# Gate and branch work of the merge stage placed in the end of the joint decode of a hybrid decoder layer

## The chip, the cores and the metric

The kernel runs on one core of a Trainium2 chip. The metric is the device time of one execution, in microseconds (us), and the median of several executions is compared. One profiled execution stands behind every row of the trace; its clock of TensorE is the granted one, 1.00 meaning the full level of 2.4 GHz and 0.50 the lower level of 1.2 GHz.

Engines are called as in the profile: PE is TensorE (PEld its weight loads), DVE is VectorE, ACT is ScalarE, POOL is GpSimd and SP is SyncE. DMA queue q0 holds the transfers that POOL issues, q1 those that SP issues.

## What is computed

One layer of a decoder with two token mixers, for a prompt of 256 rows and for 8 sequences of 4 new rows each (32 sample rows) that attend to 2048 cached rows. So 288 token rows go through each weight matrix.

```python
D_MODEL = 1024; SEQ = 256; DEC_BATCH = 8; DEC_SEQ = 4; PAST_LEN = 2048
NSA_HEADS = 8; FOX_HEADS = 8; HEAD_DIM = 64; D_FF = 3 * D_MODEL
# Layer:  h = x + W_out( sig(gA) * W_oA(NSA(xn)) + sig(gB) * W_oB(FoX(xn)) )
#         y = h + W_down( gelu(causal_dwconv3(RMSNorm(h) W_up)) * (RMSNorm(h) W_gate) )
def merge_branches(x, o_cmp, o_sel, o_win, ng, o_fox, ga, gb, p):
    B, T = x.shape[:2]
    o_a = ng[..., 0:1] * o_cmp + ng[..., 1:2] * o_sel + ng[..., 2:3] * o_win
    ya = jnp.einsum('bte,ed->btd', o_a.reshape(B, T, D_QA), p['w_o_a'])
    yb = jnp.einsum('bte,ed->btd', o_fox.reshape(B, T, D_FOX), p['w_o_b'])
    return x + jnp.einsum('bte,ed->btd', ga * ya + gb * yb, p['w_out'])
```

The gate columns gA and gB are 2048 columns of the input projection; they depend on the normalised tokens alone, not on the attention. The cached rows of FoX and of the selected branch of NSA are fetched through a page table.

## The kernel before

The stages follow one another with all engines meeting between them: tokens, projection, heads, prompt attention, compression, **decode** (the attention of the sample rows over the caches), **merge** (gates, output projections, W_out) and ffn. Every f32 operand of a large product is split in a high and a low part, the high one by ACT (`split_high`, L232) and the low one by DVE (`split_low`, L237), and `product` (L244 to L246) is three matmuls.

**Decode** (`stage_decode`) goes through two halves of four sequences. Its order is written by hand in `decode_steps`, as a list of steps that every engine walks through and of which each does its own share; L1233 to L1237 are its last part. `decode_order` puts the transposes (`turn`) of a step ahead of the products of the step before. A step `vals(1, i)` multiplies one block of cached FoX values (L1586), `nsa_vals(1, b)` the selected NSA values of one sequence (L1552 and L1555, into one bank of PSUM that DVE copies to `nsa_slot_sums` at L1804 and reports in `nacc_taken`; the products of b wait for the copy of b-1), `fold` adds up slots, `merge` and `out` finish a branch. Cached rows arrive in a ring of `DEC_RING` = 7 slots of 1.05 MB, 84 items in all. POOL gathers them (L1286) as soon as a slot's last product is done, 4 of them already in the compression stage; the four items of the window caches are loaded by SP (L1395). Transposed keys take turns in three buffers `keys_turned`, and transposes in four banks.

The last loads of decode belong to merge. SP waits for the last keys, for the third set of transposed NSA probabilities and for the landing of `vals(1, 11)`, then issues tile 0 of the gate weights (`load_gates`, L1893 to L1896: two DMAs of 512 KB whose contiguous pieces are 128 f32, 512 bytes), and after all eight copies of `nsa_slot_sums` tile 0 of w_o (`load_wo`, L1902). ACT and DVE split gate tile 0 as their last work of the stage.

**Merge** (`stage_merge`) first transposes the prompt's branch outputs (`oa`, `ob`, L2007, 16 transposes) and splits them, then runs a loop over 8 tiles of 128 columns of D, two in each pass: 48 matmuls of gate products (two gates x 8 k-tiles x 3) and 24 of branch products for a tile. ACT takes the sigmoid, DVE multiplies and adds (L2157 to L2162), and the merged tiles are split for the last product with w_out, whose 8 row blocks are split in high and low meanwhile. After the last tile the products with w_out follow.

Of the kernel before, what the change touches and what calls it, by code (L numbers as in the profile page):

```python
# [15 lines left out]
P = 128  # L16
# [151 lines left out]
class Core:  # L168
# [31 lines left out]

    def constants(self, group, ctx, loaded):

        src = self.d[f"consts_{group}"]
        t = self.sb(f"consts_{group}", [P, src.shape[1]], ctx=ctx)
        at = 0
# [140 lines left out]
def stage_project(c, z, w, w_loaded):  # L346
# [3 lines left out]
    with c.stage() as ctx:  # L350
        wh = [c.sb(f"w_in_high{u}", [P, KD, ZC], F32R, ctx=ctx) for u in range(2)]
        wl = [c.sb(f"w_in_low{u}", [P, KD, ZC], F32R, ctx=ctx) for u in range(2)]
# [517 lines left out]
def stage_compress(c, chunks, z_at):  # L870
# [8 lines left out]
    with c.stage() as ctx:  # L879
# [14 lines left out]
        w1l = c.sb("cmp_w1_low", [P, 2 * CS, CH], F32R, ctx=ctx)  # L894
# [32 lines left out]
        def _(pool):  # L927
# [28 lines left out]
            for n in range(4):  # L956
                pool.wait_ge(turned, NSTEP - 4 if n < 2 else NSTEP)
                gather_decode_rows(c, n)
# [241 lines left out]
DEC_RING = 7  # L1200
# [3 lines left out]
def decode_steps():  # L1204
# [15 lines left out]
    rows = [("rows", "both", 0, 0)]  # L1220
    start = (fox(0, 0) + [("sums", "both", 0, 0)] + fox(0, 1, 2) + rows + fox(0, 3, 4) + new("nsa", 0) + new("fox", 0) + fox(0, 5) + exps("cmp", 0, 0)
# [12 lines left out]
           + nsa(1, 4) + vals(1, 4) + fold("fox", 1, 0) + nsa_probs(1, 0, 1) + vals(1, 5) + exps("sel", 1, 0, 1, 2) + nsa_probs(1, 2) + vals(1, 6) + exps("sel", 1, 3, 4)  # L1234
# [12 lines left out]
def decode_order(steps):  # L1247

    order, pending = [], None
    for step in steps:  # L1250
        if step[0] in ("keys", "probs", "out"):
# [43 lines left out]
def stage_decode(c):  # L1295
# [8 lines left out]
    engine_of = lambda kind, job, i, x: (int(x != 2) if (kind, job) == ("keys", "nsa") else x % 2 if kind == "keys" else 0 if kind == "out" or (job == "fox" and i == 0) else i % 2)  # L1304

    items = [(step, x) for step in steps for x in range({"keys": 4, "probs": 1, "out": 1}.get(step[0], 0))]
    first = {step: t for t, (step, x) in reversed(list(enumerate(items)))}
    engine = [engine_of(step[0], step[1], step[3], x) for step, x in items]
    copies = [engine[:t + 1].count(engine[t]) for t in range(len(items))]
    done = {}  # L1310
# [9 lines left out]
    kbuf = {step: n % 3 for n, step in enumerate(keys)}  # L1320
    with c.stage() as ctx:
        tiles = [x[:, :].rearrange("p (a e) -> p a e", a=4) for x in c.stream]
        kT = [c.at(f"keys_turned{u}", [P, 4, 4 * P], F32, u * 4 * 4 * 4 * P) for u in range(3)]
        FL = c.sb("fox_logits", [P, (SLOTS + 1) * P], ctx=ctx)
        L = {br: c.sb(f"{br}_logits", [P, W[br]], ctx=ctx) for br in W}
        pT = [c.at(f"nsa_probs_turned{u}", [P, 4 * P], F32, (12 + u) * 4 * 4 * P) for u in range(2)]
        turned_probs = lambda i: pT[0][:, :] if i == 2 else pT[1][:, (0, P, 0, 2 * P)[i]:(P, 2 * P, 0, 3 * P)[i]] if i < 4 else L["sel"][:, (i - 4) * 4 * P:(i - 3) * 4 * P]
        acc = [c.at(f"fox_slot_sums{u}", [P, FW], F32, (14 + u) * 4 * FW) for u in range(2)]
# [13 lines left out]
        selx = c.sb("row_mask_and_shift", [P, P], ctx=ctx)  # L1342
# [12 lines left out]
        load_nsa, load_select = c.constants("nsa", ctx, nsa_in), c.constants("select", ctx, select_in)  # L1355
# [12 lines left out]
        bank = lambda t: c.ps[t % 4]  # L1368
# [16 lines left out]
        def _(sp):  # L1385
# [10 lines left out]
            for step in (keys[-1], ("probs", "nsa", 1, 2)):  # L1396
                sp.wait_ge(products, done[step])
            landed(sp, ("vals", "fox", 1, 11))
            load_gates(c, sp, c.gates, c.gates_in, 0)
            sp.wait_ge(nacc_taken, 8)  # L1400
            load_wo(c, sp, c.wo, c.wo_in, 0)

        @block.gpsimd
        def _(pool):
            for n in range(4, len(ring)):
                if window(ring[n]):
                    continue
                if n >= R:
                    release(pool, n - R)
                gather_decode_rows(c, n)  # L1410

        @block.tensor
        def _(pe):
            ident = c.k("ident")

            def free_bank(t):
                if t >= 4:
                    pe.wait_ge(copied[engine[t - 4]], copies[t - 4])
# [39 lines left out]
            def turn_out(step):  # L1458
# [6 lines left out]
                ins.then_inc(turned, 1)  # L1465

# [126 lines left out]
            for act, step in order:  # L1593
                kind, job, half, i = step
                if act == "turn":
                    if kind == "keys":
                        turn_keys(step)
                    elif kind == "out":
                        turn_out(step)
                    elif job == "fox":  # L1600
# [15 lines left out]
                elif kind == "sums":  # L1616
                    sums().then_inc(products, 1)

        def take_turned(eng, step, e, copy):

            kind, job, half, i = step
            if kind == "keys":
                n = keys.index(step)
                for x in range(4):
# [4 lines left out]
                    if n >= 3:  # L1629
                        eng.wait_ge(products, done[keys[n - 3]])  # L1630
# [18 lines left out]
        def _(act):  # L1649
# [15 lines left out]
            for what, step in order:  # L1665
                kind, job, half, i = step
                if what == "turn":
# [3 lines left out]
            act.wait_ge(c.gates_in, 32)  # L1671
# [3 lines left out]
        def _(dve):  # L1675
# [178 lines left out]
            for act, step in order:  # L1854
                kind, job, half, i = step
                if act == "turn":
                    if kind == "out":
                        take_out(step)
                    else:
# [29 lines left out]
            dve.wait_ge(c.merge_high, 1)  # L1889
            split_low(nc, c.gates_low[:, :, :, :], c.gates[:, :, :, :], c.gates_high[:, :, :, :]).then_inc(c.merge_low, 1)  # L1890
# [14 lines left out]
def stage_merge(c, h, hTh, hTl, ffn):  # L1905
# [8 lines left out]
    with c.stage() as ctx:  # L1914
# [9 lines left out]
        oh = c.sb("branch_out_high", [P, 2, 4, NTOK], F32R, ctx=ctx)  # L1924
        ol = c.sb("branch_out_low", [P, 2, 4, NTOK], F32R, ctx=ctx)
# [21 lines left out]
        wt_free = [4 * KD - 4, 4 * KD - 4, 4 * KD - 4, 4 * KD - 2, 4 * KD - 2, 4 * KD, 4 * KD, 4 * KD]  # L1947
# [633 lines left out]
```

## Time and profile before

| what | us |
|---|---|
| median of 3 runs | 976.39 (976.25 to 977.01) |
| the profiled execution | 969.93 |
| its span, first to last instruction | 967.9 |
| mean granted clock in it | 0.958 |
| decode, by the loads of its constants and the first instruction of PE in merge | 364.21 to 596.29 |
| merge up to the first product with w_out | 596.29 to 679.73 |

Over the span the profile gives PE 867.2 us busy of 967.9, DVE 531.2, ACT 367.1 and POOL 152.2. In a row of windows the two numbers behind an engine's busy time and count are the granted clock and the DMA share, the mean busy share of the 16 DMA engines; of a timeline row the square brackets give the idle time before it and what ended it. Shares slightly over 1 come from packets that overlap.

### The profile page before, as it was taken

How to read it: one execution, taken by the hardware profiler on the slowest of the kernel's cores; microseconds unless marked ns; L12 is line 12 of the kernel's file. 1: busy time of each engine (PE TensorE's matmuls, PEld its weight loads, DVE VectorE, ACT ScalarE, POOL GpSimd, SP SyncE). 2: the span in 40 equal slices, each digit the busy share in tenths (PEclk: the TensorE clock that was granted, in tenths of full speed). 3: DMA queues.
4: the chain of work that ended last, by engine and by line, in shares of the span. 5: the costliest groups of instructions: out<-in, count | busy, mean ns of one | idle time of the engine just before them, and what ended most of it. 6: DMA issues, size and time to landing. Idle time of an engine off the chain costs nothing. (4 is left out here: it accounts for less than half of the span.)

```text
span 967.9 us, 18265 instructions
## 1 busy us (share of the span) xinstructions
PE 867.2 (90%) x7225; PEld 711.8 (74%) x7225; DVE 531.2 (55%) x982; ACT 367.1 (38%) x657; POOL 152.2 (16%) x255
## 2 busy tenths in 40 slices
PE   2899538979999999999999976999979999999996
PEld 1788337778988987665665533999669989898984
DVE  5544377863343476673465524555556656566654
ACT  2232455544243433363223412434325444344430
POOL 0000303301112103323333330000001101010100
PEclk9899877999999999999999986999979999999999
DMA  6352196017422349989999997968124553465311
GB/s 210 121 166 76 32 286 233 25 52 170 175 94 88 108 156 373 382 307 380 415 419 414 375 417 213 237 166 300 43 70 153 206 182 130 133 204 184 130 43 58
DMA packets 95963, 191.82 MB, mean 198 GB/s; under 512 B 7418, under 2 KB 74778, under 8 KB 83514
## 3 DMA queue, kind: packets, MB, share of 16 engines
q1 hardware_dynamic: 80060, 87.58, 29.4%
q0 software_dynamic: 14544, 102.90, 27.3%
q8 instruction: 45, 0.74, 0.3%
q10 hardware_dynamic: 1296, 0.45, 0.2%
q14 instruction: 18, 0.15, 0.0%
HBM read 187.44 MB, written 7.64 MB: 202 GB/s over the span
## 5 line engine op out<-in xcount | busy, mean ns | idle before, releaser
L244 PE MATMUL banks<-tokens_turned_high,w_gates_high 128*128 128x288 f32 x320 | 96.9, 303 | 3.7 <-PEq L191 2.3
L1429 PEld LDWEIGHTS banks<-consts_base,stream_rows 128*128 128x128 f32 x672 | 74.4, 143 | 33.3 <-issue 27.3
L246 PE MATMUL banks<-tokens_turned_high,w_gates_low 128*128 128x288 f32 x320 | 96.7, 302 | 0.0
L245 PE MATMUL banks<-tokens_turned_low,w_gates_high 128*128 128x288 f32 x320 | 95.4, 298 | 0.0
L1650 ACT ACTIVATE keys_turned<-banks 128x512 f32<-128x512 f32 x94 | 55.1, 596 | 103.8 <-PE banks L1429 103.7
L1429 PE MATMUL banks<-consts_base,stream_rows 128*128 128x128 f32 x672 | 83.8, 278 | 6.9 <-DMA stream_rows<-in_state_win_k 2.2
L995 PE MATMUL banks<-chunks_turned_high,cmp_w_high 64*128 64x256 f32 (+1 forms) x512 | 76.3, 293 | 5.3 <-DVE cmp_w_low L237 2.7
L995 PE MATMUL banks<-chunks_turned_low,cmp_w_high 64*128 64x256 f32 (+1 forms) x512 | 73.1, 280 | 0.0
L995 PE MATMUL banks<-chunks_turned_high,cmp_w_low 64*128 64x256 f32 (+1 forms) x512 | 72.9, 280 | 0.0
L1631 DVE COPY keys_turned<-banks 128x512 f32<-128x512 f32 x74 | 50.4, 690 | 32.8 <-PE banks L1429 30.0
L244 PEld LDWEIGHTS banks<-tokens_turned_high,w_gates_high 128*128 128x128 f32 x320 | 62.2, 194 | 4.9 <-issue 2.7
L245 PEld LDWEIGHTS banks<-tokens_turned_low,w_gates_high 128*128 128x128 f32 x320 | 62.9, 197 | 0.5
L237 DVE TENSOR_TENSOR chunks_turned_low<-banks,chunks_turned_high 128x512 fp32r<-128x512 f32 x64 | 41.1, 684 | 40.1 <-ACT chunks_turned_high L232 40.1
L246 PEld LDWEIGHTS banks<-tokens_turned_high,w_gates_low 128*128 128x128 f32 x320 | 61.9, 193 | 0.0
L232 ACT ACTIVATE chunks_turned_high<-banks 128x512 fp32r<-128x512 f32 x64 | 34.7, 596 | 69.7 <-PE banks L972 69.7
L995 PEld LDWEIGHTS banks<-chunks_turned_high,cmp_w_high 64*128 64x128 f32 x512 | 48.7, 185 | 12.7 <-issue 9.1
L244 PE MATMUL banks<-tokens_turned_high,w_up_gate_high 128*128 128x288 f32 x192 | 57.9, 302 | 0.0
L246 PE MATMUL banks<-tokens_turned_high,w_up_gate_low 128*128 128x288 f32 x192 | 56.9, 296 | 0.0
L245 PE MATMUL banks<-tokens_turned_low,w_up_gate_high 128*128 128x288 f32 x192 | 56.0, 292 | 0.0
L995 PEld LDWEIGHTS banks<-chunks_turned_high,cmp_w_low 64*128 64x128 f32 x512 | 48.8, 186 | 0.0
L995 PEld LDWEIGHTS banks<-chunks_turned_low,cmp_w_high 64*128 64x128 f32 x512 | 48.7, 185 | 0.0
L2422 POOL COPY conv_new_state<-up_turned 128x2 f32 (+1 forms) x24 | 16.7, 694 | 200.6 <-ACT up_turned L2391 200.6
(429 smaller groups left out, 2058.8 us busy)
## 6 DMA issues: line engine op xcount, KB each, us to landing
w_up_gate<-in_w_up SPq DMA_DIRECT2D x12, 1024.0 KB, 7.3
w_up_gate<-in_w_gate SPq DMA_DIRECT2D x12, 1024.0 KB, 9.8
w_down<-in_w_down SPq DMA_DIRECT2D x12, 1024.0 KB, 5.0
w_in_slot<-in_w_in SPq DMA_DIRECT2D x8, 1424.0 KB, 6.2
w_gates<-in_w_in SPq DMA_DIRECT2D x16, 512.0 KB, 5.4
cmp_w<-in_cmp_w_k SPq DMA_DIRECT2D x4, 512.0 KB, 21.2
cmp_w<-in_cmp_w_v SPq DMA_DIRECT2D x4, 512.0 KB, 11.3
stream_rows<-in_state_win_k SPq DMA_DIRECT2D x8, 256.0 KB, 8.7
```

What stands on the lines that cost most here:

```text
L232: return nc.scalar.activation(high, x, ACT.Copy)
L237: return nc.vector.tensor_tensor(low, x, high.bitcast(F32), ALU.subtract)
L244: nc.tensor.matmul(out, lh, rh, start=start, stop=False, **kw)
L245: nc.tensor.matmul(out, lh, rl, start=False, stop=False, **kw)
L246: return nc.tensor.matmul(out, ll, rh, start=False, stop=stop, **kw)
L995: ins = nc.tensor.matmul(c.ps[4 + g][:, 0:w], x[rows, half * CS + 4 * q + i, :], y[k % 2][rows, i, src], start=(q + i + half + part == 0), ...
L1429: ins = nc.tensor.transpose(bank(t)[:, q * P:(q + 1) * P], src, ident)
L1631: copy(kT[kbuf[step]][:, x, :], bank(t)).then_inc(copied[e], 1)
L1650: copy = lambda a, b: nc.scalar.activation(a, b, ACT.Copy)
L2422: nc.gpsimd.tensor_copy(dst[:, :, 0:2], ue[f][:, SEQ:SEQ + 2].unsqueeze(1))
```

## The change

- **Gates in decode.** The gate products of merge tiles 0 and 1 run in decode as four groups of 24 matmuls, `gates(n, x)`, behind `nsa_vals(1, 1)`, `nsa_vals(1, 2)`, `vals(1, 12)` and `vals(1, 13)`. Their weights are split by steps `split(0)`, just ahead of `nsa_vals(1, 0)`, and `split(1)`; `split(2)` is w_o of tile 0. The low part of gates tile 0 overwrites the raw weights in place. Banks 0 to 3 receive the sums, so transposes use two banks from the gates on (`bank_of`, `user_before`).
- **Branch outputs in decode.** The 16 transposes of the prompt's branch outputs and their splits are four steps `branch(0)` to `branch(3)`.
- **Loads.** SP issues gates tile 0 once the products of the last keys are done and `vals(1, 6)` has landed; gates tile 1 after the last transposed probabilities and the landing of `vals(1, 9)`; w_o tile 0 when slot 5 is done with; gates tile 2 after the first two groups. In merge the loads run two gate tiles and one w_o tile ahead.
- **Ring.** 8 slots in place of 7, and six items gathered in the compression stage in place of four; the two `keys_turned` buffers are what remains of three. Buffers move between a shared 16 KB region and the stage's own memory.
- **Merge.** The loop is unrolled. PE's order is branch(n), gates(n + 2); PE, ACT and DVE have no gate or branch work left but that of the six remaining gate tiles and eight branch tiles. The last combination (`combine(7)`) and its high part follow the split of w_out block 3, as before, but the splits of w_out now wait for branch sums where they waited for all sums.

```diff
-DEC_RING = 7
+DEC_RING = 8
@@ decode_steps
-           + nsa_probs(1, 3, 4) + vals(1, 7) + nsa_probs(1, 5, 6) + vals(1, 8) + fold("fox", 1, 1) + nsa_probs(1, 7) + nsa_vals(1, 0) + vals(1, 9) + nsa_vals(1, 1) + vals(1, 10)
-           + nsa_vals(1, 2) + vals(1, 11) + nsa_vals(1, 3) + vals(1, 12) + fold("fox", 1, 2) + fold("nsa", 1, 0) + merge("nsa", 1) + vals(1, 13) + out("nsa", 1) + vals(1, 14, 15)
-           + fold("fox", 1, 3) + merge("fox", 1) + out("fox", 1))
+           + branch(1) + nsa_probs(1, 3, 4) + vals(1, 7) + nsa_probs(1, 5, 6) + branch(2) + vals(1, 8) + fold("fox", 1, 1) + nsa_probs(1, 7) + split(0) + nsa_vals(1, 0) + branch(3) + vals(1, 9)
+           + nsa_vals(1, 1) + gates(0, 0) + vals(1, 10) + nsa_vals(1, 2) + gates(0, 1) + split(1) + vals(1, 11) + nsa_vals(1, 3) + fold("nsa", 1, 0) + merge("nsa", 1)
+           + vals(1, 12) + gates(1, 0) + out("nsa", 1) + fold("fox", 1, 2) + vals(1, 13) + gates(1, 1) + vals(1, 14, 15) + fold("fox", 1, 3) + merge("fox", 1) + split(2) + out("fox", 1))
@@ stage_decode, SP
-            for step in (keys[-1], ("probs", "nsa", 1, 2)):
-                sp.wait_ge(products, done[step])
-            landed(sp, ("vals", "fox", 1, 11))
+            sp.wait_ge(products, done[last_key])
+            landed(sp, ("vals", "fox", 1, 6))
             load_gates(c, sp, c.gates, c.gates_in, 0)
-            sp.wait_ge(nacc_taken, 8)
+            sp.wait_ge(turned, last_turn(("probs", "nsa", 1, 7)))
+            sp.wait_ge(nsa_taken, 14)
+            landed(sp, ("vals", "fox", 1, 9))
+            load_gates(c, sp, c.gates1, c.gates1_in, P)
+            release(sp, ring.index(last_in(5)))
             load_wo(c, sp, c.wo, c.wo_in, 0)
+            sp.wait_ge(c.gate_sums, 2)
+            load_gates(c, sp, c.gates, c.gates_in, 2 * P)
@@ stage_decode, DVE
+                if kind == "split":
+                    low, raw, high = ((c.gates_low_here, c.gates, c.gates_high), (c.gates1_low, c.gates1, c.gates1_high), (c.wo_low_here, c.wo, c.wo_high))[i]
+                    dve.wait_ge(c.merge_high, i + 1)
+                    split_low(nc, low[:, :, :, :], raw[:, :, :, :], high[:, :, :, :]).then_inc(c.merge_low, 1)
@@ stage_merge, PE
+            for n in range(KD):
+                branch_products(n)
+                if n + 2 < KD:
+                    gate_products(n + 2)
```

On DVE, near the end of decode, this stood in a row before (`nsa_slot_sums` are the copies of L1804, `fox_slot_sums` the sums of four FoX blocks):

```order
497 L1646 COPY nsa_probs_turned_4560<-banks 128x512
498 L1646 COPY sel_logits<-banks 128x512
499 L1836 COPY fox_slot_sums_4563<-banks 128x512
500 L1646 COPY sel_logits<-banks 128x512
501 L1804 COPY nsa_slot_sums<-banks 128x128 x3
502 L1836 COPY fox_slot_sums_4562<-banks 128x512
```

and this stands there now:

```order
502 L1714 COPY sel_logits<-banks 128x512
503 L251 TENSOR_TENSOR branch_out_low<-banks,branch_out_high 128x4x128
504 L251 TENSOR_TENSOR w_gates_low_in_place<-w_gates_49,w_gates_high_50 128x2048
505 L1881 COPY nsa_slot_sums<-banks 128x128
506 L251 TENSOR_TENSOR branch_out_low<-banks,branch_out_high 128x4x128
507 L1881 COPY nsa_slot_sums<-banks 128x128 x2
508 L251 TENSOR_TENSOR w_gates_low_early<-w_gates_early,w_gates_high_early 128x2048
509 L1913 COPY fox_slot_sums<-banks 128x512
```

The low split of gates tile 0 is now ahead of all the second half's copies of `nsa_slot_sums`.

On PE, at the same place, before:

```order
1358 L1552 MATMUL banks<-sample_rows_kept,nsa_probs_turned_4561 32x128
1359 L1555 MATMUL banks<-stream_rows,sel_logits 32x128 x16
1360 L1586 MATMUL banks<-stream_rows,fox_probs_turned 32x512 x4
1361 L1552 MATMUL banks<-sample_rows_kept,nsa_probs_turned_4561 32x128
1362 L1555 MATMUL banks<-stream_rows,sel_logits 32x128 x16
1363 L1586 MATMUL banks<-stream_rows,fox_probs_turned 32x512 x4
```

and now (L1616 and L1619 are L1552 and L1555 of before, L1650 is L1586, L1513 the transposes of the branch outputs):

```order
1361 L1616 MATMUL banks<-sample_rows_kept,nsa_probs_turned 32x128
1362 L1619 MATMUL banks<-stream_rows,sel_logits 32x128 x16
1363 L1513 MATMUL banks<-consts_base,h_rows 128x128 x4
1364 L1650 MATMUL banks<-stream_rows,fox_probs_turned 32x512 x4
1365 L1616 MATMUL banks<-sample_rows_kept,nsa_probs_turned 32x128
1366 L1619 MATMUL banks<-stream_rows,sel_logits 32x128 x16
1367 L258 MATMUL banks<-tokens_turned_high,w_gates_high_50 128x288
1368 L259 MATMUL banks<-tokens_turned_low,w_gates_high_50 128x288
1369 L260 MATMUL banks<-tokens_turned_high,w_gates_low_in_place 128x288
```

The gate products follow `nsa_vals(1, 1)`, whose first matmul (row 1365) waits for the first of the DVE copies that stand behind the split.

On SP, the loads behind the window caches were, before:

```order
69 L1395 DMA stream_rows<-in_state_win_v 128x512 x4
70 L1896 DMA w_gates_49<-in_w_in 128x8x128 x2
71 L1902 DMA w_o_52<-in_w_o_a 128x4x128
72 L1902 DMA w_o_52<-in_w_o_b 128x4x128
73 L188 UNCONDITIONAL_BRANCH
```

and are now:

```order
69 L1431 DMA stream_rows_67<-in_state_win_v 128x512 x4
70 L1978 DMA w_gates_49<-in_w_in 128x8x128 x2
71 L1978 DMA w_gates_early<-in_w_in 128x8x128 x2
72 L1984 DMA w_o_52<-in_w_o_a 128x4x128
73 L1984 DMA w_o_52<-in_w_o_b 128x4x128
74 L1978 DMA w_gates_49<-in_w_in 128x8x128 x2
75 L188 UNCONDITIONAL_BRANCH
```

Three gate tiles are loaded in decode where one was, the first of them earlier in the order of steps.

## Rows read from the trace of the kernel before

**Rows 1.** Windows: PE, PEld, DVE, ACT, POOL busy, PEclk, DMA share, GB/s.
```profile
540.00:560.00 20.00, 19.73 (x198) 10.29 (x194) 9.55 (x21) 8.80 (x21) 7.87 (x9) 1.00 0.99 392
566.00:576.00 10.00, 5.33 (x97) 2.69 (x93) 1.45 (x4) 0.00 (x0) 3.75 (x4) 0.95 1.02 420
...
600.00:605.00 5.00, 3.65 (x15) 3.65 (x16) 2.76 (x5) 3.29 (x5) 1.25 (x2) 0.50 1.10 328
...
640.00:680.00 40.00, 40.00 (x304) 39.95 (x303) 22.85 (x32) 16.66 (x22) 0.00 (x0) 1.00 0.83 264
```
**Rows 2.** Waits of PE from 380 to 720 us: total, times, longest.
```profile
PE banks L1586 <- DMA stream_rows<-in_cache_fox_v,fox_row: 3.4, 4, 1.4
...
PE banks L1552 <- DMA stream_rows<-in_cache_sel_v,eighth_row: 2.8, 2, 1.4
```
**Rows 3.** Timeline of SP's queue: start, us, line, transfer.
```profile
506.36 1.75 SPq L1395 DMA_DIRECT2D stream_rows<-in_state_win_k  x4
...
573.21 1.01 SPq L1896 DMA_DIRECT2D w_gates<-in_w_in  x2
...
596.24 0.99 SPq L1896 DMA_DIRECT2D w_gates<-in_w_in  x2
```
**Rows 4.** DMA queues, 577 to 578 us: packets, MB, share of 16 engines.
```profile
q0 software_dynamic: 52, 0.40, 96.8%
q1 hardware_dynamic: 48, 0.02, 8.6%
```
**Rows 5.** DMA queues, 583 to 584 us.
```profile
q0 software_dynamic: 49, 0.35, 85.6%
q1 hardware_dynamic: 81, 0.04, 14.3%
```
**Rows 6.** DMA queues, 586 to 587 us.
```profile
q1 hardware_dynamic: 583, 0.29, 116.7%
```
**Rows 7.** Timeline, the second half's window keys.
```profile
523.43 3.32 PE L1429 MATMUL banks<-consts_base,stream_rows 128*128 128x128 f32 x16 [2.23 <-DMA stream_rows<-in_state_win_k]
```
**Rows 8.** Timeline, last keys to second NSA values: start, us, engine, line, [idle before].
```profile
545.33 1.97 PE L1429 MATMUL banks<-consts_base,stream_rows 128*128 128x128 f32 x16
...
551.86 1.04 PE L1524 MATMUL banks<-keys_turned,nsa_q_decode 128*32 128x512 f32 x8
...
565.88 0.29 DVE L1804 COPY nsa_slot_sums<-banks 128x128 f32<-128x128 f32 x1 [4.10 <-PE banks L1555]
...
566.43 0.27 PE L1552 MATMUL banks<-sample_rows_kept,nsa_probs_turned 128*32 128x128 f32 x1
...
566.57 1.10 PE L1555 MATMUL banks<-stream_rows,sel_logits 128*32 128x128 f32 x29
...
586.56 1.06 PE L1586 MATMUL banks<-stream_rows,fox_probs_turned 128*32 128x512 f32 x8 [1.32 <-DMA stream_rows<-in_cache_fox_v,fox_row]
```
**Rows 9.** Timeline, end of decode and start of merge.
```profile
588.43 1.68 PE L1591 MATMUL banks<-fox_slot_sums,consts_base 128*32 128x512 f32 x2 [0.80 <-DVE fox_slot_sums L1836]
...
589.16 1.91 ACT L232 ACTIVATE w_gates_high<-w_gates 128x2048 fp32r<-128x2048 f32 x1 [25.05 <-DMA w_gates<-in_w_in]
...
593.07 2.28 DVE L237 TENSOR_TENSOR w_gates_low<-w_gates,w_gates_high 128x2048 fp32r<-128x2048 f32 x1
...
596.29 3.65 PE L2007 MATMUL banks<-consts_base,h_rows 128*128 128x128 f32 x16 [4.06 <-PEq L191]
...
600.47 0.30 ACT L232 ACTIVATE branch_out_high<-nsa_sample_out_turned 128x128 fp32r<-128x128 f32 x1
...
601.21 0.28 DVE L237 TENSOR_TENSOR branch_out_low<-nsa_sample_out_turned,branch_out_high 128x128 fp32r<-128x128 f32 x1
...
601.35 0.61 PE L244 MATMUL banks<-tokens_turned_high,w_gates_high 128*128 128x288 f32 x1 [1.41 <-DVE branch_out_low L237]
```
**Rows 10.** Timeline of DVE, around the last tile and the splits of w_out.
```profile
673.04 2.36 DVE L237 TENSOR_TENSOR w_out_low<-w_out_rows,w_out_high 128x1024 fp32r<-128x1024 f32 x2 [0.40 <-ACT w_out_high L232]
...
679.05 0.45 DVE L2157 TENSOR_TENSOR merge_gates<-banks,merge_gates 128x288 f32<-128x288 f32 x1
```
**Rows 11.** Timeline of PE, the first product with w_out.
```profile
679.73 0.39 PE L244 MATMUL banks<-w_out_high,merged_high 128*128 128x512 f32 x1
```

More of the change, by code:

```diff
@@ L1250, in decode_order @@
     for step in steps:
-        if step[0] in ("keys", "probs", "out"):
+        if step[0] in ("keys", "probs", "out", "branch"):
             order.append(("turn", step))
@@ L1309, in stage_decode @@
     copies = [engine[:t + 1].count(engine[t]) for t in range(len(items))]
+    before_gates = sum(1 for step, x in items if steps.index(step) < steps.index(("gates", "both", 0, 0)))
+    bank_of = [t % 4 if t < before_gates else 2 + t % 2 for t in range(len(items))]
+    user_before = [max([v for v in range(t) if bank_of[v] == bank_of[t]], default=None) for t in range(len(items))]
     done = {}
@@ L1416, in free_bank @@
             def free_bank(t):
[L1417 to L1418 removed]
+                v = user_before[t]
+                if v is not None:
+                    pe.wait_ge(copied[engine[v]], copies[v])
             def turn_keys(step):
@@ L1465, in turn_out, with turn_branch, gate_products @@
                 ins.then_inc(turned, 1)
+            def turn_branch(step):
+                i, t = step[3], first[step]
+                free_bank(t)
+                for j in range(4):
+                    ins = nc.tensor.transpose(bank(t)[:, j * P:(j + 1) * P], (c.oa, c.ob)[i // 2][:, i % 2, j * P:(j + 1) * P], ident)
+                ins.then_inc(turned, 1)
+            def gate_products(n, x):
+                pe.wait_ge(c.merge_low, n + 1)
+                if n == 0:
+                    t = max(t for t in range(len(items)) if bank_of[t] == x)
+                    pe.wait_ge(copied[engine[t]], copies[t])
+                elif x == 0:
+                    pe.wait_ge(fox_taken, 10)
+                else:
+                    pe.wait_ge(out_ready["nsa"], 2)
+                high, low = ((c.gates_high, c.gates_low_here), (c.gates1_high, c.gates1_low))[n]
+                for k in range(KD):
+                    ins = product(nc, c.ps[4 * n + x][:, 0:NTOK], (high[:, x, k, :], low[:, x, k, :]), (c.fTh[:, k, :], c.fTl[:, k, :]),
+                                  start=(k == 0), stop=(k == KD - 1))
+                ins.then_inc(c.gate_sums, 1)
             def sums():
@@ L1666, in _ @@
                 kind, job, half, i = step
-                if what == "turn":
+                if kind == "branch":
+                    t = first[step]
+                    act.wait_ge(turned, t + 1)
+                    act.wait_ge(products, done[last_key])
+                    split_high(nc, o_cols(c.branch_high, i), o_bank(t)).then_inc(branch_high, 1)
+                elif what == "turn":
                     take_turned(act, step, 1, copy)
@@ new lines, in gate_products @@
+            def gate_products(n):
+                u = n % 2
+                pe.wait_ge(w_low, split_done["gates", n])
+                pe.wait_ge(sig, 2 * n - 2)
+                for x in range(2):
+                    for k in range(KD):
+                        ins = product(nc, c.ps[4 * u + x][:, 0:NTOK], (wgh[u][:, x, k, :], wgl[u][:, x, k, :]), (c.fTh[:, k, :], c.fTl[:, k, :]),
+                                      start=(k == 0), stop=(k == KD - 1))
+                    ins.then_inc(gate_sums, 1)
@@ L2164, in take @@
-                split_low(nc, ml[:, bass.ds(f, 1), :], m[u][:, 0:SEQ].unsqueeze(1), mh[:, bass.ds(f, 1), :]).then_inc(m_low, 1)
-            loop(dve, KD // 2, lambda i: steps(i, split, take))
+            low_weights("gates", 2)
+            for n in range(KD):
+                if n + 1 < KD:
+                    low_weights("wo", n + 1)
+                if n + 3 < KD:
+                    low_weights("gates", n + 3)
+                if n:
+                    low_merged(n - 1)
+                if n + 1 < KD:
+                    combine(n)
```

277 lines of the change are left out of this document (155 added, 122 removed).

## The prediction

> **What bounds the kernel now.** I read the clock and span first, then the windows of busy time over decode and merge, then PE's waits, the DMA queues microsecond by microsecond, and last the timeline where the change acts. There are two regimes. In decode from 540 on, the transfers set the time: the DMA share is 0.99 to 1.02 while PE falls from 19.73 us of 20 to 5.33 of 10 [rows 1], and what PE waits for is the ring, 3.4 us for FoX values and 2.8 us for selected values [rows 2]. In merge PE sets it: 40.00 us busy of 40 at full clock with the DMA share at 0.83 [rows 1]. The change takes work from where PE is the limit and puts it where PE had 6.2 us of waits to give. That is sound, provided that the weights are there in time.
>
> **What merge loses.** Before, it runs 83.4 us from PE's first transpose at 596.29 to the first w_out product at 679.73 [rows 9, 11]. One product matmul at full clock takes 40.00/304 = 0.132 us, at the low level 3.65/15 = 0.243 [rows 1]. Two gate tiles are 96 matmuls, 12.7 us. What stays is 480 x 0.132 = 63.4 us. Ahead of it come the splits of the sample outputs, about 1.4 us (two highs of 0.30, two lows of 0.28 and their hand-overs) in place of the 5.1 us from 596.29 to 601.35 [rows 9]. PE comes from some 7 us of near idleness, so I take the first 17 matmuls at the low level, as before: 17 x 0.111 = 1.9 us. The end gets worse: the last 24 matmuls of PE now are branch tile 7 instead of 72 of gates and branches, so the splits of w_out, which DVE did from 673.04 on under those [rows 10], start only about 2.5 us behind branch tile 6 and the first is ready about 1.1 us after PE wants it; and the combination of tile 7 now waits behind four splits (1.2 us each), where PE needs its banks at k = 1: about 1.6 us. Together 1.4 + 63.4 + 1.9 + 2.7 = 69.4 us, **14.0 us less** than before. Unrolling, h_rows loaded earlier and the third gate tile's load (12.7 us of PE work stand ahead of its need) I take as nothing; if gate tile 3 came late, it would cost up to 2 us.
>
> **What decode gains in work.** 96 gate matmuls and 16 transposes, and 1 MB more of weights twice. If PE only had to do them, its 6.2 us of waits would take half, and the other half would be paid for partly by the ring being one item ahead.
>
> **When gates tile 0 arrives.** This is the term on which the rest hangs. SP issues it after the last keys' products, 551.86 + 1.04 = 552.9 [rows 8], with the ring at full load. The rows show how the two queues share: from 577 to 578 us q0 moved 52 records and q1 48, but q0's carry 0.40 MB and q1's 0.02 [rows 4]. They take turns record by record, and a gate record is 512 bytes where the ring's is 8 KB. As long as the ring is busy q1 gets about 50 records a microsecond (81 in the one where the ring runs dry [rows 5]); alone it gets 583 [rows 6]. Gates tile 0 is 1 MB, 2048 records and some for completion: 41 us beside the ring, 3.6 alone. Before, it was issued at 573.21 [rows 3], 11 us before the ring ended, and the split waited until 589.16 [rows 9] behind nothing that needed it. The window keys of the second half agree: 1 MB in 2 KB records, issued at 506.36, was awaited by PE until 523.43, 17 us [rows 3, 7]. So: first records at 552.9 + 3.3 = 556.2 (3.3 us is what 573.21 took to its first records, from the same queue rows). The ring's last item before ended near 584; now it is one item ahead (of the two additional items loaded early I count one: decode starts with the queue full in either kernel), and one item is held back because PE stands still, so 2 x 2.65 us less, and 2 us more for sharing with the gates: 581. Until then 25 x 50 = 1250 records, the remaining 815 at 570 take 1.4 us: 582.4. From the last record to ACT's start I take 1.8 us (before, the count of q1's records from 576 on reaches 2064 at about 587.4, and ACT starts at 589.16 [rows 9]): 584.2.
>
> The Trainium skill says in "DMA: Bandwidth & Descriptors", section "Queues, rings and completion order", that an engine drains a whole packet, typically 9 to 17 descriptors, from one queue before it turns to the next. The records counted here rather show single ones in turn. By that rule, with a ring item's 8 records per engine as a packet, the 130 gate records per engine would need 8 to 14 turns of 2.65 us, and land at about 577 to 593.
>
> **Who waits for that.** ACT's split is 1.91 us, DVE's 2.28 [rows 9], and behind DVE's stand now the copies of `nsa_slot_sums`, 0.29 us [rows 8]. PE's `nsa_vals(1, 1)` waits for the first of them, by the order of instructions. It starts at 566.43 before [rows 8]; now at 584.2 + 1.9 + 2.3 + 0.1 + 0.3 = **588.8**. All of PE's queue stands behind it: the remaining values, the gates, and through the slots' release the ring's last item. PE idles some 22 us, and its clock falls: after the wait that ended at 523.43 sixteen transposes took 3.32 us [rows 7], where 1.97 is what they take otherwise [rows 8]. At the start of merge the low level lasted some 4 us [rows 1, 9], which at a little over half speed loses about 2.2 us.
>
> From 588.8 to the start of `vals(1, 15)`: three NSA values at 1.0 (0.27 + 1.10, overlapping [rows 8]) 3.0, five FoX values at 1.06 5.3, the gates 12.7, folds 1.5 (1.68 at the low level for one [rows 9], half of it at full, and about 0.7 for the other), the output transpose 0.15, its wait 0.9, the low clock 2.2: 25.7 us, so 614.5 against 586.56 [rows 8], **+27.9**. From there to merge it was 9.7 us; the 2.28 us low split of gates is gone from the end [rows 9] and the fold runs at full clock: 7.0, **-2.7**. Decode becomes 25.2 us longer. Loads of gates tile 1 and w_o follow tile 0 on q1 with the ring all but dry and are there before PE is.
>
> **Sum.** +27.9 - 2.7 - 14.0 = **+11.2 us**: 969.93 becomes 981.1 on the profiled execution, and 976.39 becomes **987.6** on the median, which lies 6.5 above it; I add the difference to the median.
>
> Two further edits go at nothing. Two `keys_turned` buffers instead of three: PE would need to be three steps ahead of the copies to feel it, and the DMA is the limit in those stretches; if that cover were gone it costs a copy of 0.6 us on each of 10 NSA steps at the very most. The two items gathered ahead may give 0 to 5.3 us of ring time; I took 2.65. If all 5.3, the gates land 2.7 earlier and the sum is +8.5.
>
> **Rivals.**
> 1. *The gates are in time, the change is faster.* If the engines shared by bytes or q1 were served in bursts, 1 MB in the 2 MB that move in 5 us, they would land at about 561, before DVE reaches the split. Then PE pays 12.7 us and gets 6.2 of waits and about 2.6 of the ring's lead back: +4 in decode, -2.7 at its end, -14.0 in merge: -12.7, 963.7, within 958 to 970. For it: PE's queue in merge has nothing else to hide. Against it: the counts of rows 4. 0.20, mostly for what I could have misread in how much is queued.
> 2. *The gates land some 8 us earlier than I say.* If an engine took 17 of its 130 gate records (2064 over 16) between two whole ring items of 2.65 us, 8 turns would do, 21 us from 556: about 577, not 582.4; a ring that drains 5.3 us sooner gives as much. Both, or one and a shorter stall elsewhere, take 8 us off: 22 - 8 = 14 us of stall, +3, with a median of 974 to 980. The packets of the Trainium skill's page named above are such a way. 0.12, of which 0.02 is faster, 0.03 within 0.2%.
> 3. *The stall is as I say and comes with more*: PE at the low level through the gates (up to 9 us for 80 matmuls more), gate tile 3 late by 2, or q1 slower than 50: 993 to 1002. 0.08.
>
> **How the numbers follow.** The forecast of a stall of about 22 us has 0.60 and its own range 980 to 993 (all 5.3 us of the early items gives 985, transitions at nothing 985, both and a quicker restart 980; a late ring 993). Faster by over 0.2% (which is about what a measurement of this kernel tells from no change): 0.20 from rival 1 and 0.02 from rival 2, 0.22. Within 0.2%: 0.03 from rival 2 and 0.01 from the low end of rival 1's sum with a longer decode, 0.04. Slower: 0.74, the forecast, rival 3 and the rest of rival 2, less that 0.01. For 8 in 10 the range must leave out part of rival 1 and the top: 969 to 996.
>
> **What would show it.** In the profile of the changed kernel: ACT's split of gates tile 0 starts near 584, not 561; PE has a wait of about 22 us ahead of L1616, ended by the DVE copy of `nsa_slot_sums`, with a granted clock of 0.5 behind it; the DMA queues between 556 and 581 show 50 records a microsecond on q1; merge takes 69 us with two small waits of PE at the w_out products. If the split starts before 566, the term of the arrival is wrong and with it the sign. If it starts near 584 and PE doesn't wait, I misread who needs the copy. If merge takes over 73 us, the gain there is wrong.

## The result and the profile after: 1.2% slower

The changed kernel takes 984.96 us in the median of 11 runs (981.33 to 989.99), the kernel before 973.9 beside it (968.81 to 977.01): a ratio of 1.0117, 95% interval 1.0094 to 1.0140, or +11.4 us. The profiled execution took 984.09 us, with a span of 981.5 at a mean clock of 0.951. The forecast named +11.2 us and a median of 987.6; the absolute number lies 2.6 too high, because the kernel before came out at 973.9 here and not at 976.39. The span of the profiled execution is 13.6 us longer than that of before; 1.7 of it lies ahead of decode, whose first load stands at 365.91 in place of 364.21. Other executions below start decode anywhere from 364.3 to 369.4, so where small differences count I measure from that load.

What PE waits for from 340 to 740 us (total, times, longest), after; it answers to [rows 2]:

```profile
PE banks L1616 <- DVE nsa_slot_sums L1881: 20.9, 1, 20.9
PE banks L258 <- DVE branch_out_low L251: 3.1, 1, 3.1
...
PE banks L258 <- DVE w_gates_low L251: 2.6, 1, 2.6
...
PE banks L2134 <- DVE merge_gates L2243: 1.0, 1, 1.0
...
PE banks L258 <- DVE w_out_low L251: 0.8, 1, 0.8
```

The waits for the ring of rows 2 are gone, all 6.2 us of them, and one wait of 20.9 us for the copy of `nsa_slot_sums` is in their place. The windows of after show it (columns as in [rows 1]):

```profile
566.00:584.00 18.00, 1.70 (x14) 0.58 (x12) 0.00 (x0) 0.12 (x1) 1.87 (x2) 0.64 1.04 385
588.00:591.00 3.00, 2.43 (x35) 1.93 (x36) 0.92 (x3) 1.21 (x1) 0.00 (x0) 0.50 0.00 0
591.00:595.00 4.00, 4.00 (x28) 3.54 (x32) 0.29 (x1) 0.00 (x0) 0.94 (x1) 0.92 0.54 150
```

From 566 to 584 PE, DVE and ACT all but stand still while the DMA engines are full, and the granted clock is at the low level when PE restarts. The timeline of after names the chain, from the load's issue to the restart (it answers to [rows 3, 8, 9]):

```profile
551.26 1.01 SPq L1978 DMA_DIRECT2D w_gates<-in_w_in  x2
...
583.88 1.91 ACT L246 ACTIVATE w_gates_high<-w_gates 128x2048 fp32r<-128x2048 f32 x1 [19.38 <-DMA w_gates<-in_w_in]
...
585.83 2.29 DVE L251 TENSOR_TENSOR w_gates_low_in_place<-w_gates,w_gates_high 128x2048 fp32r<-128x2048 f32 x1 [22.04 <-ACT w_gates_high L246]
...
588.04 0.28 DVE L1881 COPY nsa_slot_sums<-banks 128x128 f32<-128x128 f32 x1
...
588.57 0.39 PE L1616 MATMUL banks<-sample_rows_kept,nsa_probs_turned 128*32 128x128 f32 x1 [20.87 <-DVE nsa_slot_sums L1881]
```

The load is issued at 551 and its second half lands 32.2 us after its issue. The profile's view of the tile `w_gates` from 545 to 590 us says so for the two transfers:

```profile
DMA to landing us min/median/max: 25.1/28.7/32.2
```

In between, the DMA queues of after, 570 to 571 us (records, MB, share; it answers to [rows 4]):

```profile
q0 software_dynamic: 51, 0.37, 89.0%
q1 hardware_dynamic: 51, 0.03, 9.1%
```

One for one. Equal counts in a microsecond would also come from turns of several records each, if both queues' turns were equally long. The trace speaks against it: a ring record takes some 0.31 us, and in stretches of that length q1 starts 16.0 records from 557 to 579 us, with a standard deviation of 2.0; turns of eight records on 16 engines would scatter by about 10 (my estimate from these durations).

In merge the first w_out product comes at 692.32, 72.2 us after the stage's first load at 620.08, where it was 83.5 before (596.24 to 679.73).

### The profile page after: what moved, and what is told of

It reads as the page before. It is cut to its first block and busy times, and to the rows that moved or that the text cites. A ratio compares the mean times of both kernels' runs of the same rounds, so it can differ in the third digit from the quotient of the medians.

```text
span 981.5 us, 18144 instructions
## 1 busy us (share of the span) xinstructions
PE 868.5 (88%) x7225; PEld 715.1 (73%) x7225; DVE 529.4 (54%) x982; ACT 366.6 (37%) x657; POOL 153.0 (16%) x255
## 5 line engine op out<-in xcount | busy, mean ns | idle before, releaser
L258 PE MATMUL banks<-tokens_turned_high,w_gates_high 128*128 128x288 f32 x304 | 92.2, 303 | 4.9 <-DVE w_gates_low L251 2.6
L259 PE MATMUL banks<-tokens_turned_low,w_gates_high 128*128 128x288 f32 x304 | 90.8, 299 | 0.0
L260 PE MATMUL banks<-tokens_turned_high,w_gates_low 128*128 128x288 f32 x288 | 87.1, 302 | 0.0
L258 PEld LDWEIGHTS banks<-tokens_turned_high,w_gates_high 128*128 128x128 f32 x304 | 59.1, 194 | 6.5 <-issue 3.3
L259 PEld LDWEIGHTS banks<-tokens_turned_low,w_gates_high 128*128 128x128 f32 x304 | 59.5, 196 | 0.4
L1011 PEld LDWEIGHTS banks<-chunks_turned_high,cmp_w_high 64*128 64x128 f32 x512 | 49.5, 188 | 12.7 <-issue 9.2
L260 PEld LDWEIGHTS banks<-tokens_turned_high,w_gates_low 128*128 128x128 f32 x288 | 55.6, 193 | 0.0
```

The source lines that it names most:

```text
L258: nc.tensor.matmul(out, lh, rh, start=start, stop=False, **kw)
L259: nc.tensor.matmul(out, lh, rl, start=False, stop=False, **kw)
L260: return nc.tensor.matmul(out, ll, rh, start=False, stop=stop, **kw)
L1011: ins = nc.tensor.matmul(c.ps[4 + g][:, 0:w], x[rows, half * CS + 4 * q + i, :], y[k % 2][rows, i, src], start=(q + i + half + part == 0), ...
```

## The experiments

All ratios are to the kernel before, timed on the same chip; its median in the three groups was 972.6, 972.6 and 972.8 us.

### Is it the number of records? (wide_first, wide_both)

```diff
-            load_gates(c, sp, c.gates, c.gates_in, 0)
+            for x in range(2):
+                sp.dma_start(c.gates[:, x, :, :].rearrange("p k e -> p (k e)"), d["w_in"][0, x * P:(x + 1) * P, 0:KD * P]).then_inc(c.gates_in, 16)
```

> The load of gates tile 0 keeps its 1 MB, its place and its queue, but takes other columns of w_in, so that each contiguous record is 4 KB instead of 512 B (256 records instead of 2048; the gate sums of tile 0 are therefore of other columns). Theory 1, the queues take turns record by record: 256 records at some 35 a microsecond beside the ring land at about 562, ACT's split starts near 565 instead of 583.9, and the wait of PE before the second selected values (L1616) shrinks from 20.9 us to under 3. Tile 1, still in 512-byte records and issued at 564, then lands only after the ring is dry, at about 586, its low split ends near 592, and PE now waits some 18 us ahead of the fold of the NSA sums behind that split; the whole is 6 to 9 us shorter than the changed kernel. Theory 2, any megabyte beside the ring is late, by its bytes: the split stays at 583 to 585 and the time at that of the changed kernel.

This kernel leaves out the layer's own gates for tile 0: it reads as many values from other columns of w_in. Measured: 977.99 us, ratio 1.0046 (1.0016 to 1.0075), 7 us shorter than the changed kernel. Its DMA queues from 556 to 557 us, and its timeline:

```profile
q0 software_dynamic: 39, 0.29, 69.0%
q1 hardware_dynamic: 37, 0.15, 36.7%
```
```profile
563.26 1.91 ACT L246 ACTIVATE w_gates_high<-w_gates 128x2048 fp32r<-128x2048 f32 x1
565.21 2.29 DVE L251 TENSOR_TENSOR w_gates_low_in_place<-w_gates,w_gates_high 128x2048 fp32r<-128x2048 f32 x1 [2.62 <-ACT w_gates_high L246]
```

Again one record for one, 37 against 39, but each now carries 4 KB: q1 moves 0.15 MB a microsecond, not 0.03. The split starts 20.6 us earlier (19.6 against the start of decode), and PE's wait at the second selected values falls to 1.4 us. PE's longest wait is now the next one, behind the split of tile 1, which still came in 512-byte records:

```profile
PE banks L1627 <- DVE nsa_slot_sums L1882: 13.2, 1, 13.2
```

So the 20 us of earlier arrival bought 7. I had expected 18 us for this wait; the size of the total was right.

> As the run before, and gates tile 1 too is loaded in 4 KB records of other columns. Theory 1: no wait of PE over 3 us behind either split; vals(1, 15) starts at about 592 instead of 613.5, and the whole is some 20 us shorter than the changed kernel, 8 to 11 us shorter than before: this is what the change would give if its loads were there. Theory 2: as the changed kernel, or a later stall of the same size. Theory 3, the stall is only the first of several limits and the ring would set the same end: the gain stays under 10 us.

Its edit is the one above for tile 1 too. Measured: 965.06 us, ratio 0.9907 (0.9876 to 0.9938): 20 us shorter than the changed kernel, and shorter than before by 7.5 us in the medians, 9 by the ratio. No wait over 3.1 us is left in decode and merge. As many bytes, the same destinations, the same queue and the same order of instructions; what differs is which columns of w_in are read, and with them the record size. That the landing is late by the number of records is shown, and so is what the change is worth where its loads arrive.

### Placement or queue? (late_gates, pool_first, pool_tuned, tuned_on_sp)

```diff
-           ... + nsa_probs(1, 7) + split(0) + nsa_vals(1, 0) + branch(3) + vals(1, 9)
-           + nsa_vals(1, 1) + gates(0, 0) + vals(1, 10) + nsa_vals(1, 2) + gates(0, 1) + split(1) + ...
+           + vals(1, 12) + out("nsa", 1) + fold("fox", 1, 2) + vals(1, 13) + vals(1, 14, 15) + split(0) + fold("fox", 1, 3) + gates(0, 0) + merge("fox", 1) + split(1)
+           + out("fox", 1) + gates(0, 1) + gates(1, 0) + gates(1, 1) + split(2))
```

> The same loads as in the changed kernel, but the splits of gates tiles 0 and 1 and all four groups of gate products stand behind vals(1, 15), so nothing of the attention waits for them. Theory 1: the landing of tile 0 is unchanged or a little later (584 to 586), vals(1, 15) starts at 584 to 587 as before the change, the gates follow from about 590.5 on and are not hidden by anything; PE starts merge at about 609 and the first w_out product is near 681 (692.3 in the changed kernel, 679.7 before): 9 to 12 us shorter than the changed kernel, within 3 us of before. If the harm of the change were in merge or in the ring rather than in the stall, the time would stay within 3 us of the changed kernel.

Measured: 973.21 us, ratio 1.002 (0.9986 to 1.0055), 11.8 us shorter than the changed kernel and not to be told from before. The split is at 586.53, the first w_out product at 678.78. With nothing behind the late weights the loss is gone; with nothing of the gates hidden the gain is gone too. The wait itself did the harm, not the ring or merge.

Then the load on the other queue, in front of ring item 76 (a shortened cut):

```diff
+                if n == gates_before:
+                    pool.wait_ge(products, done[last_key])
+                    load_gates(c, pool, c.gates, c.gates0_in, 0)
                 gather_decode_rows(c, n)
```

> Gates tile 0, in its 512-byte records, is issued by POOL between the gathers of ring items 75 and 76, so that it lies in q0 in line with the ring and not beside it. Theory 1 (records in turn between queues, whole transfers in line within one): it lands behind item 75, at about 566 to 568 after 3.6 us of its own, ACT's split starts at 567 to 570, PE's wait before L1616 shrinks from 20.9 to 4 to 7 us. Gates tile 1, still on q1 beside the ring, becomes the next wait, as in the run wide_first (13.2 us there). The whole is 3 to 8 us shorter than the changed kernel. Theory 2: POOL needs long to write 2048 descriptors; its row of this transfer is then many microseconds, the ring's items behind it are late, and nothing is gained.

Measured: 979.39 us, ratio 1.0056 (1.0017 to 1.0095). The timeline of pool_first:

```profile
557.00 1.88 POOL L1979 DMA_DIRECT2D w_gates<-in_w_in  x2 [2.50 <-PE banks L1605]
...
568.99 1.91 ACT L246 ACTIVATE w_gates_high<-w_gates 128x2048 fp32r<-128x2048 f32 x1 [1.77 <-DMA w_gates<-in_w_in]
...
573.68 0.39 PE L1617 MATMUL banks<-sample_rows_kept,nsa_probs_turned 128*32 128x128 f32 x1 [3.26 <-DVE nsa_slot_sums L1882]
```

Issued at 557, landed before 569, beside a full ring. The wait is 3.3 us (4 to 7 expected), and behind the split of tile 1, on q1 as it was, PE waits 10.3 us:

```profile
PE banks L1627 <- DVE nsa_slot_sums L1882: 10.3, 1, 10.3
```

The whole is 5.6 us shorter than the changed kernel (3 to 8 expected). Theory 2 falls: POOL is busy for 1.88 us with the two transfers. My picture of it was wrong in one point, though. From 558 to 570 us the profile counts

```profile
DMA packets 769, 4.56 MB, mean 380 GB/s; under 512 B 85, under 2 KB 85, under 8 KB 341
```

that is 341 - 85 = 256 records between 2 and 8 KB, which 1 MB in records of 4 KB makes: what the profile counts as one record of this transfer from POOL holds the eight pieces of a partition, from SP each piece is one. In cost it is not one record. From 565 to 566 us, where these records go by themselves:

```profile
q0 software_dynamic: 74, 0.29, 101.3%
```

With all 16 engines busy that is 0.22 us for one, and 0.29 MB a microsecond, the pace of the 512-byte records alone [rows 6]. The 4 KB records of wide_first took 0.16 us each (37 in 36.7% of the 16 engines' microsecond). So this run took two things at once from the load, the queue beside the ring and the small records; they aren't separated.

> Both gate tiles issued by POOL in line with the ring (tile 1 before item 81), the splits placed so that no copy of nsa_slot_sums stands behind a weight that hasn't landed (split 0 behind vals(1, 10), split 1 behind vals(1, 15)), gates(0, x) behind nsa_vals(1, 2) and vals(1, 11), gates(1, x) at the end of decode, and the prompt rows loaded after merge's tile 2. Theory 1: no wait of PE over 3 us in decode; the stage ends near 603 instead of 620, merge takes 68.5 us as in h_rows_later; about 963 to 968, 5 to 9 us shorter than before. If POOL's descriptors are slow, the ring is late and the time is that of before or more.

In pool_tuned tile 1 goes the same way, ahead of ring item 81, the prompt rows are loaded later in merge (the edit of h_rows_later, below), `split(0)` stands behind `vals(1, 10)`, the gates of tile 0 behind `nsa_vals(1, 2)` and `vals(1, 11)`, the rest behind `vals(1, 15)`. Measured: 965.47 us, ratio 0.9932 (0.9905 to 0.9959), **7 us faster than before and 19 faster than the changed kernel**. Decode ends at 607.9, not at the 603 I expected, but it also began at 368.66, later than in the changed kernel; it takes 239.3 us, where that has 254.2 and the kernel before 232.0. Merge takes 67.2 us to the first w_out product (83.5 before, 72.2 in the changed kernel). The 19 us are thus those of three edits together: queue, placement and prompt rows. PE's longest waits in decode are for the ring again:

```profile
PE banks L1653 <- DMA stream_rows<-in_cache_fox_v,fox_row: 3.9, 3, 1.7
```

In this run POOL's 4 KB records also meet 512-byte records of SP's w_o load. From 581 to 582 us:

```profile
q0 software_dynamic: 65, 0.25, 82.7%
q1 hardware_dynamic: 66, 0.03, 14.6%
```

A record of POOL's with eight pieces takes one turn beside a record of SP's with one: 0.25 MB against 0.03. This is the gain of that queue for a load in short pieces.

> The order of steps of pool_tuned and its later load of the prompt rows, but both gate tiles issued by SP on q1 as in the changed kernel, beside the ring. It separates placement from queue. Theory 1: tile 0 is split at about 584 to 586 again, PE waits 14 to 19 us ahead of the first gates or of the copy of nsa_slot_sums behind that split, and the whole is 976 to 983, 11 to 17 us longer than pool_tuned. If the placement of the splits alone made pool_tuned fast, this one stays within 3 us of it.

The same order with the loads on SP: 978.2 us, ratio 1.0065 (1.0041 to 1.0088), 12.7 us more than pool_tuned, with PE's wait back at full size (14 to 19 us expected), this time ahead of the gates:

```profile
PE banks L258 <- DVE w_gates_low_in_place L251: 20.2, 1, 20.2
```

The split starts at 590.59, not at the 584 to 586 I had expected. Part of that is a start of decode at 369.39; measured from there it is 221.2 us, 3.2 more than in the changed kernel, near the 220.2 of late_gates. In both PE goes on further through the ring while the load is under way, which would account for the later landing; it was not tested. So the better placement alone would not have done it.

### The prompt rows in merge (h_rows_later, late_h)

```diff
+            pool.wait_ge(wo_sums, 6)
             pool.dma_start(h[:, 0:2, :], d["x_prompt"]...).then_inc(x_in, 16)
```

> One wait added: POOL loads the prompt rows again (1 MB in 4 KB or larger records on q0) only after the branch products of merge tile 2, not at the start of merge. In the changed kernel PE waits 2.6 us for gates tile 3, which is loaded beside them. Theory 1, records in turn: w_o of tile 1 and gates tile 3 land about 3 to 4 us earlier, the wait of 2.6 us is gone, and the whole is 2 to 3 us shorter than the changed kernel. Theory 2, the wait comes from the order on ACT and DVE: unchanged.

Measured: 983.5 us, four runs, ratio 1.0109 (1.0039 to 1.0179), which cannot tell the 2 to 3 us expected. The profile can: merge from its first load to the first w_out product is 68.5 us (619.60 to 688.14) in place of 72.2, and PE's wait for gates tile 3 is gone. The DMA queues from 626 to 629 us, of the changed kernel:

```profile
q0 software_dynamic: 240, 0.95, 77.2%
q1 hardware_dynamic: 460, 0.23, 26.4%
```

and of h_rows_later:

```profile
q1 hardware_dynamic: 1673, 0.84, 104.7%
q0 software_dynamic: 1, 0.00, 0.0%
```

The weights of q1 move at 0.08 MB a microsecond beside the prompt rows and at 0.28 without them. It is the same contention a second time, in merge. Over these three microseconds the counts are not equal, 240 to 460; in the third of them, from 628 to 629 us, they are:

```profile
q0 software_dynamic: 91, 0.35, 86.3%
q1 hardware_dynamic: 91, 0.05, 15.4%
```

In the first it is 61 of q0 to 256 of q1; there q0 takes only 57.8% of the engines' time, which would fit a queue that had no work for some of them; that is not shown.

> The edits of late_gates and h_rows_later together. If they are separate causes, their effects add: 11.8 and 1.5 us (3.7 us in the profile's merge) off the changed kernel, so 969 to 972, 1 to 4 us shorter than before, with PE's wait for gates tile 3 (2.1 us in late_gates) gone. If the prompt rows only cost because of the long decode, it stays at late_gates' time.

Measured: 969.7 us, ratio 0.996 (0.9931 to 0.999): 3.5 us less than late_gates. Merge takes 68.4 us to the first w_out product in place of late_gates' 70.8, and the wait for gates tile 3 is gone. Within what these runs can tell, the two effects add.

### Why the ring is ahead (four_early, seven_slots)

```diff
-            for n in (4, 5, 0, 1, 2, 3):
+            for n in (0, 1, 2, 3):
```

> The changed kernel with only ring items 0 to 3 gathered in the compression stage, and 4 and 5 at the start of decode. The prediction counted one ring item, 2.65 us, for the two additional early ones. If that is so, the ring runs dry 2.65 us later (583 instead of 580.5), gates tile 0 is split at about 586.5 and the whole is 2 to 3 us longer than the changed kernel. If the ring's lead is used up anyway (nothing gained by them), no difference; if both count, 5.3 us longer.

Measured: 984.66 us (four runs), ratio 1.0127 (1.0059 to 1.0195): no difference to the changed kernel. In the profile decode starts at 364.32 here and tile 0 is split at 584.09, 219.8 us later, where the changed kernel has 218.0: the two early items are worth 1.8 us of ring time, less than one item, and this run's later landing was met by an earlier start of decode and a shorter wait for gates tile 3 (1.2 for 2.6 us). The 2 to 3 us expected of the whole did not come. Two profiles of one and the same decode, the changed kernel's and h_rows_later's, differ by 0.2 us in this measure (218.0 and 217.8), which is little beside 1.8; but it is one profile of this kernel, so I count the 1.8 as indicated, not as shown.

```diff
-DEC_RING = 8
+DEC_RING = 7
```

> The changed kernel with the ring back at 7 slots (6 items still gathered early). The two early items proved to give nothing (four_early), yet the ring is ahead of before. Theory A, it is the eighth slot: with 7 the window keys of the second half are issued later, PE waits some 2 us for them again as before the change, the DMA share from 525 to 545 falls to 0.95 again, the ring runs dry 2 to 3 us later than 580.5 and the whole is 2 to 3 us longer than the changed kernel. Theory B, the lead comes from the order of steps or from two key buffers: no wait for the window keys, no difference.

Measured: 992.7 us (four runs), ratio 1.0203 (1.0152 to 1.0254). The split is 221.5 us behind the start of decode, 3.5 more than in the changed kernel, and PE waits for the window keys again, and now for the window values too:

```profile
PE banks L258 <- DVE branch_out_low L251: 7.8, 1, 7.8
PE banks L1471 <- DMA stream_rows<-in_state_win_k: 2.1, 1, 2.1
PE banks L1604 <- DMA stream_rows<-in_state_win_v: 1.9, 1, 1.9
```

Theory A holds for the landing and for the wait, not for the DMA share. The whole lost 7.7 where I had expected 2 to 3, since the edit did one thing more: with seven slots slot 5's last item is `vals(1, 14)`, so SP issues w_o tile 0 only at 621.74 and gates tile 2 at 622.70 (596.77 and 600.09 in the changed kernel), and merge begins with a wait of 7.8 us instead of 3.1. The run is thus no clean measure of the slot; the landing is. The DMA share from 525 to 545 stayed at 1.02, where I had expected 0.95, and no stretch of 5 us from 510 to 565 is under 1.00. So the wait for the window keys and the later landing are shown, a dry stretch of the engines as their cause is not.

## Why the prediction was right, step by step

**Arrival of tile 0.** Predicted: records in turn, 50 a microsecond beside the ring, ring dry at 581, split at 584.2. Measured: 51 a microsecond, the ring's last records at 581 to 582, split at 583.88. The mechanism is confirmed by wide_first and wide_both, whose edits change the record size. Two parts under it were off and cancelled. I counted one item, 2.65 us, for the ring's lead; measured from the start of decode the lead is about two, 1.8 from the early items (indicated) and 3.5 from the eighth slot, which I had left out altogether. And decode began 1.7 us later.

**Who waits.** Predicted: PE's second selected values, restart at 588.8 after some 22 us. Measured: 588.57, after 20.9. From there to `vals(1, 15)` I had 25.7 us; the last 16 matmuls of FoX values begin at 612.59, the last step's eight about 1 us later, so 25.0. The low clock held for about 3 us at the restart, where I had gone by the 4 us of the start of merge.

**Decode as a whole.** From first load to first load of merge it took 232.0 us before and 254.2 after: +22.1 where I had 25.2. Of the 3 us some 2.0 are the larger lead of the ring: the split came 218.0 us behind the first load, where the sum had 220.0. The other 1.1 are the 25.0 for 25.7 and the end of the stage, 6.5 us from `vals(1, 15)` where I had 7.0.

**Merge.** Predicted 14.0 us less. Measured 83.5 against 72.2 to the first w_out product, and 1.0 more behind it (289.2 us to the end of the span for 288.2) for the combination of tile 7, the wait at L2134, predicted at 1.6: 10.3 less. The term that failed is the earlier load of h_rows, the prompt rows, which I took as nothing: POOL issues it 1.1 us behind the stage's first load, before it was 4.0 us behind. Through it gate tile 3 came late, for which I had named a bound of 2 us. That cost 2.6 us of waiting and, with h_rows_later as the measure, 3.7 us altogether; without it merge is 68.5 + 1.0 = 69.5 us, and the sum had 69.4. The failure was one of applying the rule only once: I had the records in turn in decode, and called the earlier load of the prompt rows nothing in merge, where it stands beside q1 in the same way.

**Sum.** +25.2 - 14.0 = +11.2 against +11.4 by the ratio. The agreement to 0.2 us is luck: decode was put 3 us too high and merge's gain 4 us too high. The two profiles give 22.1 - 10.3 = +11.8 for the two stages, and 1.7 more ahead of decode, where the granted clock from 330 to 345 us was 0.89 for 1.00; another execution of the same decode, in h_rows_later, takes 255.2 us for the stage, so each stage's number is good to about 1 us.

**Rivals.** The first, gates in time, is what wide_both is: 965.06 us where 963.7 was worked out for it. That nearness is in part the lower base of its group, 972.6 for 976.39: the gain is 7.5 us in the medians and 9 by the ratio, where the rival had 12.7. In the profile decode is 1.4 us longer than before, near the 1.3 of the rival, and merge with what follows 11.0 shorter, not 14.0; the prompt rows are beside the gates in this run too.

The Trainium skill's rule that an engine drains a whole packet of typically 9 to 17 descriptors before it turns to another queue ("DMA: Bandwidth & Descriptors", section "Queues, rings and completion order") is not what SP's queue shows: 51 records to 51 with pieces of 512 bytes, 37 to 39 with 4 KB ones, so one piece for each turn. For that queue the measurement decides. POOL's queue is nearer to the rule: the records of its weight load hold eight pieces each, and go as one turn, 65 to 66 in pool_tuned.

## What to carry to other kernels

Beside a queue of large records, count a load by its records and not by its bytes: here 1 MB took 3.6 us of the engines' time and 32 us to arrive. Before weights are used early, ask when they land beside what is running, and put nothing that others need behind their first use on any engine; the queue behind the waiting instruction pays, not the weights. If a load must go beside a full ring, make its records long or let it go with the ring's own queue, and then look for the next load, since the second tile's wait takes over where the first one's ends.

## What the runs showed of the hardware that I had not expected

- A weight load of eight 512-byte pieces per partition, issued by POOL, travels as 256 records of 4 KB; the same load issued by SP travels as 2048. The engines' time is the same, 0.29 MB a microsecond. Its share beside another queue is not: in pool_tuned 65 such records and 66 of 512 bytes started in the same microsecond. POOL was busy 1.88 us for both of its transfers.
- Two queues gave each other record for record where both were full: 51 and 51 (8 KB beside 512 B), 39 and 37 (8 KB beside 4 KB), 91 and 91 (4 KB beside 512 B).
- In the compression stage the granted clock was 1.00 in some executions and lower in others for the same stretch, with PE fully busy and the same work around it. From 330 to 345 us, pool_tuned and then late_gates:

```profile
330.00:345.00 15.00, 15.00 (x151) 14.39 (x152) 5.30 (x11) 3.34 (x6) 1.88 (x2) 0.77 0.24 81
```
```profile
330.00:345.00 15.00, 15.00 (x195) 14.32 (x194) 8.15 (x15) 5.79 (x9) 1.87 (x2) 1.00 0.38 136
```

The 0.77 is a mean of the two levels. From 331 to 338 us, again pool_tuned and then late_gates:

```profile
331.00:338.00 7.00, 7.00 (x56) 6.96 (x57) 0.00 (x0) 0.00 (x0) 0.00 (x0) 0.51 0.00 0
```
```profile
331.00:338.00 7.00, 7.00 (x84) 6.72 (x83) 0.47 (x1) 0.89 (x2) 0.66 (x1) 1.00 0.00 0
```

So PE ran nearly 7 us at the low level, after it had been busy for all 16.00 us from 315 to 331. Decode then started at 368.66 in the one and 366.31 in the other. Of the twelve profiles pool_first, wide_both, seven_slots and tuned_on_sp had it too (368.65, 368.15, 369.21 and 369.39), the changed kernel for about half as long (0.89), the kernel before, four_early and h_rows_later not at all (364.21 to 364.40). What decides it is open, and how much of the spread of 966.93 to 981.34 us in the runs of before comes from it was not tested.
